# The opening tile's attention: products with the values of the group in front between the two scores of a group

### What does this kernel compute?

```python
def attend(q_blk):
    sc = jnp.einsum('bqkgd,bskd->bkgqs', q_blk, k).astype(jnp.float32) * scale
    p = jax.nn.softmax(sc, axis=-1).astype(v.dtype)
    return jnp.einsum('bkgqs,bskd->bqkgd', p, v)
...
sc = jnp.einsum('bshd,bmhd->bhsm', qm, km).astype(jnp.float32) * (d ** -0.5)
p = jax.nn.softmax(sc, axis=-1).astype(vm.dtype)
return jnp.einsum('bhsm,bmhd->bshd', p, vm).reshape(b, s, MEM_WIDTH)
```

### Which lines change?

In the opening tile alone, TensorE's order in a group becomes: first score of group g, first value product of group g-1, second score, second value product. The other three tiles keep both scores ahead of both value products. No instruction is added, removed or resized, and ScalarE's and VectorE's programs are not edited.

```diff
             def attend(tb, g):
-                if g < GROUPS:
-                    for x, (h, kb) in enumerate(steps_of(g)):
-                        p = take("S", RING_S, ("sc", tb, g, x), ("ex", tb, g, x), 2)
...
-                if g:
-                    for x, (h, kb) in enumerate(steps_of(g - 1)):
-                        n = step_no(tb, g - 1, x) % NP
...
+                def score(x, h, kb):
+                    p = take("S", RING_S, ("sc", tb, g, x), ("ex", tb, g, x), 2)
...
+                    i.then_inc(s["sc"], T.up("sc", tb, g, x))
+
+                def value(x, h, kb):
+                    n = step_no(tb, g - 1, x) % NP
+                    if not kb:
+                        o = 2 * h if kb is None else 2 * h + 1
+                        if o and kb is None:
+                            e.wait_ge(s["oc"], T.at("oc", tb, o - 1))
+                        elif tb and kb is None:
+                            e.wait_ge(s["oc"], T.at("oc", tb - 1, 7))
+                        take("O", [6], ("oz", tb, o), ("oz", tb, o), 2)
+                    e.wait_ge(s["ex"], T.at("ex", tb, g - 1, x))
...
+                    i.then_inc(s["pv"], T.up("pv", tb, g - 1, x))
+
+                now = steps_of(g) if g < GROUPS else []
+                past = steps_of(g - 1) if g else []
+                if tb == 0:
+                    for x in range(2):
+                        if x < len(now):
+                            score(x, *now[x])
+                        if x < len(past):
+                            value(x, *past[x])
+                else:
+                    for x, step in enumerate(now):
+                        score(x, *step)
+                    for x, step in enumerate(past):
+                        value(x, *step)
```

More of the change, by code:

```diff
@@ L502, in attend @@
             def attend(tb, g):
-                if g < GROUPS:
-                    for x, (h, kb) in enumerate(steps_of(g)):
-                        p = take("S", RING_S, ("sc", tb, g, x), ("ex", tb, g, x), 2)
[L507 to L514, removed]
-                            for a in range(2):
[L516 to L522, removed]
@@ new lines, in score @@
+                def score(x, h, kb):
+                    p = take("S", RING_S, ("sc", tb, g, x), ("ex", tb, g, x), 2)
+                    if g == 0:
+                        e.wait_ge(s["qmt"], T.at("qmt", tb, 3))
+                    if g == 1 and x == 0:
+                        e.wait_ge(s["qev"], T.at("qev", tb, 3))
+                        if tb == 0:
+                            e.wait_ge(s["kt"], T.at("kt", NA - 1))
+                            e.wait_ge(s["vv"], T.at("vv", NA - 1, 1))
+                    if kb is None:
+                        for a in range(2):
+                            i = e.matmul(p[:, a, :], lhsT=KmT[:, h, a * 128:(a + 1) * 128], rhs=QmO[:, h, :],
+                                         start=True, stop=True)
+                    else:
+                        for a in range(2):
+                            i = e.matmul(p[:, a, :], lhsT=KT[a * 64:(a + 1) * 64, kb * 128:(kb + 1) * 128],
+                                         rhs=QO[a * 64:(a + 1) * 64, h, :], start=True, stop=True)
+                    i.then_inc(s["sc"], T.up("sc", tb, g, x))
@@ new lines, in value @@
+                def value(x, h, kb):
[8 more added lines that the diff above has]
+                    e.wait_ge(s["ex"], T.at("ex", tb, g - 1, x))
+                    if kb is None:
+                        for o, w in ((6, Vm), (7, None)):
+                            for a in range(2):
+                                i = e.matmul(ps[:, o, :], lhsT=ones[:, :] if w is None else w[:, a, h * 128:(h + 1) * 128],
+                                             rhs=mx[:, n, a * 512:(a + 1) * 512], start=(a == 0), stop=(a == 1))
+                    else:
+                        for a in range(2):
+                            i = e.matmul(ps[:, 6 + a, :], lhsT=V[:, kb, a * 64:a * 64 + 128],
+                                         rhs=mx[:, n, a * 512:(a + 1) * 512], start=(kb == 0), stop=(kb == 31))
+                    i.then_inc(s["pv"], T.up("pv", tb, g - 1, x))
```

### Where does the old version spend its time?

The page is one execution under the profiler, slowest core; times in us unless marked ns, Lnnn a source line. Parts: engine busy times, 40 slices in busy tenths (PEclk is TensorE's granted clock), DMA queues, the critical chain, the costliest instruction groups (busy, mean ns, idle before and its releaser), DMA issues.

```text
span 2493.5 us, 35214 instructions; the slowest of 8 cores (2469.7 to 2493.5 us)
## 1 busy us (share of the span) xinstructions
PE 2319.9 (93%) x11328; PEld 1028.4 (41%) x11552; DVE 1033.8 (41%) x1779; ACT 1037.5 (42%) x1500; POOL 181.1 (7%) x342
## 2 busy tenths in 40 slices
PE   6999999999999999777788999998999989999898
PEld 2444545454545454332234333443333443333443
DVE  4114534352535342433157343456334573443512
ACT  2122223221222221368824677443776246774311
POOL 1110010101010100000000000000000100000010
PEclk9999999999999999999999999999999999999999
DMA  9874696969495848392176520466311655203471
GB/s 203 139 116 118 142 198 152 167 152 167 106 161 113 158 95 150 93 192 76 35 169 119 93 69 18 148 143 111 68 44 43 208 104 98 68 26 119 127 128 42
DMA packets 70590, 291.47 MB, mean 117 GB/s; under 512 B 7952, under 2 KB 8208, under 8 KB 62096
## 3 DMA queue, kind: packets, MB, share of 16 engines
q0 software_dynamic: 48096, 204.10, 44.8%
q1 hardware_dynamic: 22320, 85.10, 10.1%
HBM read 426.14 MB, written 32.51 MB: 184 GB/s over the span
## 4 chain that ended last, share of the span: by engine, by line
PE 82%; DVE 5%; DMA 5%; issue 4%; ACT 4%; DVEq 0%; ACTq 0%; SPq 0%; POOL 0%; POOLq 0%
PE ps L370 34%; PE ps L397 18%; PE ps L541 9%; PE ps L551 6%; PE ps L520 5%; DMA wun<-wu 2%; ACT mx L807 2%; PE ps L573 2%; PE ps L334 1%; PE ps L344 1%; PE ps L587 1%; PE ps L407 1%; PE ps L459 1%; DMA wun<-b_pr 1%; DMA xr<-xin 1%
## 5 line engine op out<-in xcount | busy, mean ns | idle before, releaser
L370 PE MATMUL ps<-hT,wun 128*128 128x512 bf16 (+1 forms) x3814 | 880.5, 382 | 25.7 <-DVE sg L1370 10.1
L807 ACT ACTIVATE mx<-ps 128x1024 bf16<-128x1024 f32 x528 | 513.6, 1022 | 155.3 <-PE ps L520 130.6
L370 PEld LDWEIGHTS ps<-hT,wun 128*128 128x128 bf16 x3904 | 383.4, 99 | 471.0 <-issue 42.5
L397 PE MATMUL ps<-wd,AT 128*128 128x512 bf16 x1893 | 432.2, 379 | 2.3
L731 ACT ACTIVATE sg<-ps 128x512 f32<-128x512 f32 x198 | 118.0, 596 | 553.0 <-PE ps L370 547.2
L397 PEld LDWEIGHTS ps<-wd,AT 128*128 128x128 bf16 x1936 | 188.9, 98 | 225.6
L973 DVE TENSOR_TENSOR AT<-sg,ps 128x512 bf16<-128x512 f32 x176 | 120.6, 687 | 387.5 <-PE ps L370 378.3
L541 PE MATMUL ps<-mx,V 128*128 128x512 bf16 x987 | 258.3, 381 | 8.7 <-issue 4.0
L520 PE MATMUL ps<-QO,KT 64*128 64x512 bf16 x1024 | 176.7, 382 | 39.2 <-ACT mx L807 37.2
L551 PE MATMUL ps<-hM,wun 128*128 128x512 bf16 x756 | 182.7, 384 | 18.1 <-ACT AT L862 12.1
L683 ACT ACTIVATE junk<-ps 128x1024 bf16<-128x1024 f32 (+1 forms) x76 | 67.6, 890 | 276.0 <-PE ps L397 209.1
(11 more groups left out here) (169 smaller groups left out, 1772.2 us busy)
## 6 DMA issues: line engine op xcount, KB each, us to landing
wun<-wg POOLq DMA_DIRECT2D x121, 512.0 KB, 7.2
wun<-wu POOLq DMA_DIRECT2D x121, 512.0 KB, 9.0
xr<-xin SPq DMA_DIRECT2D x64, 512.0 KB, 8.7
wun<-b_bg POOLq DMA_DIRECT2D x18, 1024.0 KB, 5.6
wun<-b_pr POOLq DMA_DIRECT2D x18, 512.0 KB, 5.7
x1s<-xr SPq DMA_DIRECT2D x16, 512.0 KB, 2.6
xr<-x1s SPq DMA_DIRECT2D x16, 512.0 KB, 9.0
out<-xr SPq DMA_DIRECT2D x16, 512.0 KB, 2.6
```

The costliest lines, as they stand in the source:

```text
L370: i = e.matmul(p[:, n0:n1], lhsT=weights(key, 8)[:, k, c * 128:(c + 1) * 128], rhs=src[:, k, n0:n1], start=(k == 0), stop=(k == 7))
L397: i = e.matmul(p, lhsT=act_t(t, j)[:, b * 128:(b + 1) * 128], rhs=wd[:, j, a * 512:(a + 1) * 512], start=(j == 0), stop=(j == NJ - 1))
L807: e.activation(out=mx[:, n % NP, :], in_=ps[:, b:b + 2, :].rearrange("p a n -> p (a n)"), func=AF.Exp, scale=SC_M if kb is None else SC_A) ...
```

### How fast was the old version?

| | |
|---|---|
| time, median of 3 runs | 2492.62 us |
| profiled execution: its time, its span on the slowest core | 2495.08 us, 2493.5 us |
| spans of the 8 cores | 2469.7 to 2493.5 us |
| busy, whole span: TensorE, ScalarE, VectorE | 93%, 42%, 41% |
| opening tile's attention | first score matmul at 1087.4 us, last value products at 1255.68 us |
| in 1150 to 1200 us of it: TensorE, ScalarE, VectorE busy | 39.23, 41.25, 10.67 us |
| granted TensorE clock in 1150 to 1200 us | 1.00 |
| exponentials (L807), all tiles | x528, 1022 ns each |
| score matmuls (L520), all tiles | x1024, 176.7 us busy |
| value matmuls (L541), all tiles | x987, 258.3 us busy |

### Faster or slower?

Run time went down by 0.62%.

The changed kernel took 2474.41 us (median of 5 runs, lowest 2469.91), the kernel before 2489.16 us beside it: a ratio of 0.9938 with a 95% interval of 0.992 to 0.9956, 14.75 us between the medians. Two of the five changed runs, 2622.29 and 2737.85 us (one die at a granted clock of 0.87 to 0.94), and one of the five before, 2640.13 us, were slowed and stand outside the ratio; the medians of the others are 2472.42 and 2488.03 us.

A forecast was written before the change was run, and what follows sets the result against it. ScalarE's exponentials were taken to set the pace in the opening tile's attention, with about 25 us of waits; less 9 at pieces and 1 at heads' starts, 15 to 17 us saved gives 2476 us, 8 in 10 within 2468 to 2487.

The forecast's parts named there:

- Its sum, 15 to 17 us: Opening tile's attention: about 25 us of ScalarE's waits, less 9 behind pieces and 1 at heads' starts, would be saved.
- the wait for value products vanishes: Opening tile's attention: ScalarE's 0.36 us wait per plain group, 14.6 us in 140 us, should vanish.
- behind a piece 0.3 to 0.5 us stay: After each of 24 projection pieces, TensorE needs some 2.4 us against 1.94 of exponentials, leaving about 9 us of waits.
- The 1 us given up at the heads' starts: At four heads' starts the value product waits for VectorE's copies ahead of the second score, costing 1 us.
- Nothing behind the stage should eat this: After the opening tile's attention, the merge and its 13 us loss to w_out's load move earlier, keeping the gain.
- The strongest way to the other side: Second score late for ScalarE at every group, w_out's load no earlier: 0.2 us more in 68 groups, about 2506 us.

### Why was the prediction right, and which terms were off?

The main cause of the 14.75 us: TensorE takes its matmuls in order, and in the order before both value products stood behind the second score, which waits for the last exponential. This held ScalarE in two ways, and the change relieves both by putting one value product into the time in which TensorE stood waiting. First, an exponential needs the value product three steps back to have read its tile; this wait was 17.3 us of the stage and is 0 after. Second, TensorE had one value product more to do between the last exponential's end and the next group's first score. Each was shown alone in the order of before: a fourth tile, which removes only the first, shortened the stage from 168.7 to 160.7 us; moving half a projection piece forward between the two scores, which leaves the first at 17.9 us and relieves only the second, gave 160.4 us; both together gave 155.2, against 153.8 us with the change. In the change the second relief shows as a wait that hardly grew: behind the pieces ScalarE waited 8.1 us for scores before and 8.6 after, although it now comes to them earlier.

The Trainium skill, PSUM — Partial Sum Buffer, section Engine vs sequencer instructions, says that matmuls start and complete in program order. The trace agrees (kernel before):

```profile
1102.77 2.84 ACT L807 ACTIVATE mx<-ps 128x1024 bf16<-128x1024 f32 x3
...
1104.95 0.39 PE L520 MATMUL ps<-QO,KT 64*128 64x512 bf16 x2 [0.52 <-ACT mx L807]
...
1105.27 1.04 PE L541 MATMUL ps<-mx,V 128*128 128x512 bf16 x3
```

The first of the three exponentials (L807) had ended at about 1103.8 us, but its value product (L541) stood still until the score ahead of it (L520) was released after 0.52 us of idle time, and came at 1105.27.

Point by point:

- The prediction of 2476 us (2468 to 2487) against 2474.41 us holds. Its sum, 15 to 17 us, came out at its lower edge: 14.75 us between the medians, 15.0 us of the stage on full-clock cores.
- The forecast that the wait for value products vanishes was right: 17.3 us to none.
- The forecast that behind a piece 0.3 to 0.5 us stay, at each of 24 pieces, about 9 us, came close to its total by luck. ScalarE waited for a score behind only 12 of the 24 pieces, about 0.69 us behind eleven and 0.98 behind one, 8.6 us in all. Behind the other twelve it first applies an activation to the piece's results, for which it waited 3.6 us (3.3 before), a wait that the prediction had not. The forecast's own terms (0.2 + 0.39 + 0.5 + 0.9 to 1.0 + 0.39, less 1.94) also add up to 0.44 to 0.54 us and not 0.3 to 0.5, which over 24 pieces would be 11 to 13 us. One of them was short: from the start of a score pair to the start of the exponential that waited for it 0.55 us passed, where the prediction counted the pair's 0.39.
- The 1 us given up at the heads' starts is the term that was mis-sized. The sum let all the waiting there go but 1 us; 5.4 us of it stayed (1.1, 1.3, 1.3 and 1.7 us at the four heads), against 4.6 us before. Only its form changed: before, 4.1 us were waits for value products; now all are waits for scores. Seen by the pieces on each side of a head's start, the distance grew from 8.06 to 8.33 us at the second head, from 7.90 to 8.33 at the third and from 8.34 to 8.69 at the fourth, 1.0 us in all, while between other pieces three groups apart it fell from 7.2 to 7.5 us to 6.3 to 6.6.
- So 14.0 us of waits for scores stayed, not 9 and 1. What made up for it is a term that the prediction had not, though it named 1.02 us for one exponential and 1.94 for two: one that follows another without a wait overlaps it by about 0.10 us. ScalarE's waits fell from 66 to 32, 34 fewer, at 0.10 us each some 3.5 us, and its busy time fell from 139.5 to 136.0 us. The account on the slowest cores: before 139.5 busy + 17.3 + 8.6 + 3.3 waiting = 168.7; after 136.0 + 14.0 + 3.6 = 153.6. The waits gave 11.6 us, not 15 to 17, and the overlap the rest: two errors that nearly cancel.
- "Nothing behind the stage should eat this" held: from the opening tile's first key score to the next tile's the median of eight cores fell by 15.8 us, from 291.5 to 275.8, where the stage's own median fell by 12.8; from there to the end the cores took as long as before, a median of 1108.0 and 1108.1 us.
- The strongest way to the other side, a second score that comes too late at every group (about 2506 us), didn't come: ScalarE waited for scores 20 times in 68 groups.

The second head's start, which shows the cost of the new order, in the changed kernel's timeline:

```profile
1126.97 0.68 DVE L1221 COPY fin<-ps 64x512 f32<-64x512 f32 x1
...
1128.09 0.59 PE L536 MATMUL ps<-mx,Vm 128*128 128x512 bf16 x2 [1.61 <-DVE fin L1221]
...
1129.05 0.61 PE L519 MATMUL ps<-QO,KT 64*128 64x512 bf16 x4
...
1129.59 1.94 ACT L820 ACTIVATE mx<-ps 128x1024 bf16<-128x1024 f32 x2 [0.92 <-PE ps L519]
```

The value product (L536) waits for VectorE's copy of the old accumulators, and the second score now stands behind it: ScalarE waits 0.92 us. In the order before, the same place looked so:

```profile
1130.90 0.39 PE L520 MATMUL ps<-QO,KT 64*128 64x512 bf16 x2 [0.33 <-ACT mx L807]
...
1131.75 1.94 ACT L807 ACTIVATE mx<-ps 128x1024 bf16<-128x1024 f32 x2
...
1132.34 0.59 PE L537 MATMUL ps<-mx,Vm 128*128 128x512 bf16 x2 [1.04 <-DVE fin L1208]
...
1135.81 1.02 ACT L807 ACTIVATE mx<-ps 128x1024 bf16<-128x1024 f32 x1 [0.94 <-PE ps L541]
```

The score (L520) was out ahead of the value product (L537), and two exponentials ran without a gap; ScalarE paid a little later, with 0.94 us for a value product.

The Trainium skill, Perfetto Trace Analysis, section Optimization Strategy, says that the same gap repeating on the engine that should be saturated can mean that there is no room for the next tile. The wait for a value product, 40 times in the stage and mostly 0.36 us, is such a gap, and the fourth tile removed it; but that returned only 8.0 of the 15 us.

### What carries over to other kernels?

When an engine that takes its work in order stands before an instruction that waits, look for work behind it that is already released and move it in front: it adds no work, frees its buffers earlier and shortens the queue behind the wait. A total of waits is not a gain: with the wait for tiles gone by a fourth tile, 17.3 us of waiting returned 8.0 us, since the wait for scores grew by about 9 us and that for the pieces' results by 2.7, with 2.6 us given back by exponentials that now overlapped. Count what the slow engine will meet next when it arrives earlier, and count the start of each head, where the moved work brings its own wait along.

### What did the runs show of the hardware?

Exponentials of 128x1024 take 1.02 us alone, 1.94 for two and 2.85 for three in a row: about 0.10 us less for each that follows without a gap. A score pair takes TensorE 0.39 us, but 0.55 us passed between its start and the start of the exponential that waited for it.

On five of the eight cores of the changed kernel the granted clock fell at the stage's start, and those stages took 155.9 to 156.2 us instead of 153.8 to 153.9. One of them (windows of 5 us; the last but two is the clock):

```profile
1077.00:1082.00 5.00, 2.85 (x17) 1.08 (x15) 2.17 (x4) 3.82 (x4) 1.05 (x2) 0.98 1.06 170
1082.00:1087.00 5.00, 4.28 (x14) 0.94 (x13) 4.35 (x5) 2.96 (x3) 0.00 (x0) 0.50 0.84 143
1087.00:1092.00 5.00, 4.68 (x20) 1.08 (x18) 0.95 (x2) 2.75 (x4) 0.00 (x0) 0.84 0.98 234
```

The clock fell to the lower of its two levels, 1.2 GHz, after a stretch in which TensorE was busy 2.85 of 5 us, and a piece took 1.91 us there instead of 1.03. Before the change three of eight cores showed it, at 0.8 to 0.9 over 17 us. Another core with the same 2.85 of 5 us at the same place kept 1.00; why some dip and others, with the same instructions, don't, stays open. These dips account for the difference between the stage's gain on full-clock cores, 15.0 us, and in the median of all, 12.8 us.
